# Two tiles summed wholly in TensorE's banks, and normalised between the last jobs of a third

**Trace summary.** The page is one execution under the profiler, slowest core; times in us unless marked ns, Lnnn a source line. Parts: engine busy times, 40 slices in busy tenths (PEclk is TensorE's granted clock), DMA queues, the critical chain, the costliest instruction groups (busy, mean ns, idle before and its releaser), DMA issues.

```text
span 2518.2 us, 24735 instructions
## 1 busy us (share of the span) xinstructions
PE 2182.6 (87%) x8724; PEld 1516.4 (60%) x8724; DVE 1533.6 (61%) x3535; ACT 616.6 (24%) x1767; POOL 961.6 (38%) x772
## 2 busy tenths in 40 slices
PE   8999999999988989999999978888332799999992
PEld 7778768846857866677688546757332644444440
DVE  0123311202436769899678676958988987666667
ACT  1233222103112122432111122011997800000000
POOL 0000000000004434555456665626888156654554
PEclk9989999999999998898999989899555899999996
DMA  5523344444338988898899999968889399999997
GB/s 177 162 91 99 119 142 151 151 150 139 118 125 292 315 286 290 277 331 296 303 400 399 378 367 326 338 200 311 280 312 325 119 364 396 410 409 409 409 409 283
DMA packets 296688, 683.53 MB, mean 271 GB/s; under 512 B 21234, under 2 KB 134130, under 8 KB 296308
## 3 DMA queue, kind: packets, MB, share of 16 engines
q0 software_dynamic: 110592, 402.70, 43.0%
q1 hardware_dynamic: 180192, 267.59, 30.8%
q10 hardware_dynamic: 5780, 11.66, 1.4%
HBM read 679.78 MB, written 2.10 MB: 271 GB/s over the span
## 4 chain that ended last, share of the span: by engine, by line
PE 43%; DVE 21%; DMA 16%; ACT 9%; POOL 6%; issue 5%; another core or an unknown queue 0%; DVEq 0%; ACTq 0%; SPq 0%; POOLq 0%
PE bank L652 40%; DMA SLOT<-in_peer_v,EI 8%; DMA SLOT<-in_peer_u,EI 7%; DVE SLOT L1818 6%; POOL SLOT L2379 6%; DVE ACC L1832 2%; PE bank L679 2%; ACT JK L2280 2%; ACT H L2280 2%; DVE X L1832 1%; DVE H L1749 1%; ACT H L2290 1%; ACT JK L2290 1%; ACT SPREAD L2302 1%; DVE PB L1342 1%
## 5 line engine op out<-in xcount | busy, mean ns | idle before, releaser
L2379 POOL DMA_INDIRECT SLOT<-in_peer_u,EI x512 | 666.8, 1302 | 1296.4 <-DVE EI L1733 795.0
L652 PE MATMUL bank<-HT,W 128*128 128x256 f32 x4032 | 917.6, 388 | 17.7 <-issue 7.2
L652 PEld LDWEIGHTS bank<-HT,W 128*128 128x128 f32 x4032 | 776.6, 194 | 137.6 <-issue 16.8
L1818 DVE CUSTOM_DVE_ANT_0 SLOT<-SLOT,H 128x1024 f32<-128x1024 f32 x384 | 453.5, 1220 | 56.6 <-DMA SLOT<-in_peer_u,EI 54.2
L2379 POOL DMA_INDIRECT SLOT<-in_peer_v,EI x256 | 294.6, 1151 | 237.8 <-DVE X L1832 94.7
L652 PE MATMUL bank<-H,SPREAD 128*128 128x512 f32 x680 | 305.9, 599 | 7.0 <-DMA H<-in_peer_v 6.6
L652 PEld LDWEIGHTS bank<-H,SPREAD 128*128 128x128 f32 x680 | 124.5, 190 | 182.9 <-issue 128.8
L1832 DVE SCALAR_TENSOR_TENSOR X<-SLOT,AA,X 128x1024 f32<-128x1024 f32 x128 | 164.4, 1284 | 78.5 <-DMA SLOT<-in_peer_v,EI 74.9
L1818 DVE CUSTOM_DVE_ANT_0 SLOT<-SLOT,ACC 128x1024 f32<-128x1024 f32 x128 | 154.8, 1222 | 65.7 <-DMA SLOT<-in_peer_u,EI 65.3
L1832 DVE SCALAR_TENSOR_TENSOR ACC<-SLOT,AA,ACC 128x1024 f32<-128x1024 f32 x128 | 164.1, 1282 | 19.2 <-DMA SLOT<-in_peer_v,EI 12.0
L652 PE MATMUL bank<-JK,SPREAD 128*128 128x512 f32 x344 | 156.1, 596 | 1.2 <-DMA JK<-in_peer_v 1.2
(11 more groups left out here) (319 smaller groups left out, 2229.6 us busy)
## 6 DMA issues: line engine op xcount, KB each, us to landing
W<-in_w_in SPq DMA_DIRECT2D x68, 1024.0 KB
W<-in_w_up SPq DMA_DIRECT2D x44, 1024.0 KB
H<-in_peer_v SPq DMA_DIRECT2D x85, 512.0 KB
JK<-in_peer_v SPq DMA_DIRECT2D x43, 512.0 KB
W<-in_w_down SPq DMA_DIRECT2D x20, 1024.0 KB
W<-in_peer_wq SPq DMA_DIRECT2D x16, 1024.0 KB
W<-in_w_o SPq DMA_DIRECT2D x8, 1024.0 KB
W<-in_w_out SPq DMA_DIRECT2D x8, 1024.0 KB
```

The lines of the kernel that those rows point to most:

```text
L652: return e.matmul(out, lhsT, rhs, start=start, stop=stop)
L1818: e.tensor_tensor_reduce(out=x, in0=x, in1=NORMED[t], scale=1.0, scalar=0.0, op0=ALU.mult, op1=ALU.add, accum_out=AA[t % 2][:, k:k + 1]).t ...
L2379: e.indirect_dma_start(out=SLOT_OF[s], out_offset=None, in_=a["peer_v_2"] if i >= P else a["peer_u_2"], in_offset=bass.IndirectOffsetOnAxi ...
```

**Starting point.**

- median of 3 runs: 2512.84 us (2512.03 to 2520.59)
- the profiled execution: 2519.99 us, span 2518.2 us
- busy, share of the span: TensorE 87%, VectorE 61%, GpSimd 38%, ScalarE 24%
- chain that ended last: PE 43%, DVE 21%, DMA 16%, ACT 9%, POOL 6%, issue 5%
- mean granted TensorE clock: 0.917

**Reference program.**

```python
u = jnp.take(u_tab, eb, axis=0)
a = jax.nn.gelu(jnp.einsum('td,thkd->thk', xb, u).astype(jnp.float32), approximate=False)
w = (gb * a).astype(xb.dtype)
vv = jnp.take(v_tab, eb, axis=0)
return jnp.einsum('thk,thkd->td', w, vv)
...
x = x + peer_ffn(h2, ...)
return rmsnorm(x, norm_f)      # x * rsqrt(mean(x*x) + EPS) * gain
```

**Modification.** The dense tiles' own values (`SUM`) are put into the four banks by a product with the identity, ahead of the 128 slabs, so that the banks hold the whole sum. ScalarE squares the banks directly and works out the root of the mean. VectorE no longer adds the banks to `SUM`; it scales them straight into `SUM`. These outputs stand among the last 14 jobs of tile 3: one ahead of them, the other four jobs later. In the mixer, the banks of heads 2 and 3 instead of head 3 alone stay held until the output projection is done. The declarations are cut from the diff.

```diff
-        steps += jobs[2] + [("out", t, 0, 3.0) for t in DENSE]
+        steps += jobs[2][:-LAST] + [("sums", t, 0, 0.0) for t in DENSE]
+        for t in DENSE:
+            steps.append(("out", t, 0, 3.0))
+            steps += [jobs[2][-LAST + n] for n in range(4 * DENSE.index(t), 4 * DENSE.index(t) + 4)]
+        steps += jobs[2][8 - LAST:]
         assert not spreads[0]
     assert not later
     return steps
...
@@ -1047,7 +1057,7 @@
                     w.wait_ge(*a_mix["oq", g, h])
                     w.wait_ge(*mix_in["con", g])
                     mm(pb[:, 0:T], ONE, OQ[g][h], True, True).then_inc(*p_mix.mark("on", g, h))
-                    if h < 3:
+                    if h < 2:
                         held.discard(bank_of["o", g, h])
 
                 def features(q):
@@ -1135,8 +1145,15 @@
                 sums = {}
                 for t in DENSE:
                     for half in range(2):
-                        sums[t, half], b = take(("sum", t, half), (d_exp, ("sum", t, half)))
+                        sums[t, half], b = take(("sum", t, half), (d_exp, ("out", t)))
                         held.add(b)
+
+                w.wait_ge(*d_qry["acc", 0])
+                for t in DENSE:
+                    for half in range(2):
+                        if t >= GB:
+                            w.wait_ge(*d_add["row", 1, "mix", t - GB, half])
+                        mm(sums[t, half][:, :], IDENT, SUM[t][:, half * 512:half * 512 + 512], True, False)
                 for n in range(P):
                     w.wait_ge(*rows_in[n % 3]["rows", n])
                     for j, t in enumerate(DENSE):
@@ -1145,7 +1162,7 @@
                             if n0 <= n < n1:
                                 for half in range(2):
                                     k = mm(sums[t, half][:, :], part[:, n - n0, :],
-                                           VROWS[n % 3][:, half * 512:half * 512 + 512], n == 0, n == P - 1)
+                                           VROWS[n % 3][:, half * 512:half * 512 + 512], False, n == P - 1)
                     k.then_inc(*p_wts.mark("rows", n))
 
             for t_small in ("cols", "fix"):
@@ -1782,12 +1799,19 @@
                         *d_wts.mark("half_u", t))
                     w.wait_ge(*d_wts["half_u", t])
                     e.tensor_copy(HALF[t], HALF_U[t]).then_inc(*d_wts.mark("half", t))
+                elif kind == "sums":
+                    pass
                 elif kind == "out":
+                    c = dense_col(t)
+                    w.wait_ge(*a_exp["ms", t])
+                    e.reciprocal(SS[:, c + 4:c + 5], SS[:, c + 3:c + 4]).then_inc(*d_exp.mark("rs", t))
+                    w.wait_ge(*d_exp["rs", t])
+                    w.wait_ge(*nf_in["nf"])
                     for half in range(2):
-                        x = SUM[t][:, half * 512:half * 512 + 512]
-                        w.wait_ge(*p_wts["rows", P - 1])
-                        e.tensor_tensor(x, x, ps("sum", t, half)[:, :], ALU.add).then_inc(*d_exp.mark("sum", t, half))
-                    out(t)
+                        at = slice(half * 512, half * 512 + 512)
+                        k = e.scalar_tensor_tensor(SUM[t][:, at], ps("sum", t, half)[:, :], SS[:, c + 4:c + 5], NF[:, at],
+                                                   ALU.mult, ALU.mult)
+                    k.then_inc(*d_exp.mark("out", t))
                 elif kind == "picked":
                     gw = GW[t % 2].rearrange("p (h j) -> p h j", h=8)
                     w.wait_ge(*d_exp["best", t, 6, "m2", 1])
@@ -2303,6 +2327,21 @@
                                ps("spread", t, q)[:, :].rearrange("p (t n) -> p n t", t=4)[:, n0:n1, :])
                 k.then_inc(*a_wts.mark("spread", t, q))
 
+            def sums(t):
+
+                c = dense_col(t)
+                w.wait_ge(*p_wts["rows", P - 1])
+                for half in range(2):
+                    e.activation(JK[:, half * 512:half * 512 + 512], ps("sum", t, half)[:, :], ACT.Square,
+                                 accum_out=SS[:, c + half:c + half + 1]).then_inc(*a_exp.mark("sq", t, half))
+                w.wait_ge(*a_exp["sq", t, 0])
+                e.activation(SS[:, c + 2:c + 3], SS[:, c:c + 1], ACT.Identity, bias=EPS, scale=1.0 / D).then_inc(
+                    *a_exp.mark("part", t))
+                w.wait_ge(*a_exp["part", t])
+                w.wait_ge(*a_exp["sq", t, 1])
+                e.activation(SS[:, c + 3:c + 4], SS[:, c + 1:c + 2], ACT.Sqrt, bias=SS[:, c + 2:c + 3],
+                             scale=1.0 / D).then_inc(*a_exp.mark("ms", t))
+
             def out(t):
                 spare = JK if t == 0 else SLOT_OF[0]
                 e.activation(spare, SUM[t], ACT.Square, accum_out=SS[:, 12:13]).then_inc(*a_exp.mark("sq", t))
@@ -2326,9 +2365,11 @@
                     out(t)
                 elif kind == "spread":
                     spread(t, i)
+                elif kind == "sums":
+                    sums(t)
                 elif kind == "out":
-                    w.wait_ge(*d_exp["sum", t, 1])
-                    out(t)
+                    w.wait_ge(*d_exp["out", t])
+                    e.dma_start(ov[t], SUM[t]).then_inc(*out_done[t].mark("out"))
 
             e.dma_start(FIX, con("ident", 258)).then_inc(*small_in.mark("fix"))
             e.dma_start(COLS, a["cols"]).then_inc(*small_in.mark("cols"))
```

More of the change, by code:

```diff
@@ L209 @@
 KEPT = 16
+LAST = 14
 def expert_steps(g):
@@ L595, in x_ready, with dense_col @@
                     "gf2": d_add["row", g, "mix", t, half]}[name]
+        def dense_col(t):
+            return 0 if t == DENSE[0] else 16
         def half_of(t, half):
```

**Estimate beforehand.** The prediction took the end of the program to be bound by VectorE and ScalarE: 9.8 us removed there, 3.0, 1.0 and 0.5 us added, -5.3 us in sum, for 2507.5 us, from 2500 to 2515.

**After the run.** New time over old: 0.9911, so faster.

| | before | after |
|---|---|---|
| median | 2512.44 us (8 runs, 2503.45 to 2520.59) | 2489.19 us (8 runs, 2483.03 to 2496.63) |
| ratio after / before | | 0.9911, 95% interval 0.9895 to 0.9926 |
| the profiled execution | 2519.99 us, span 2518.2 us | 2487.93 us, span 2486.1 us |
| mean granted TensorE clock | 0.917 | 0.923 |
| share of the chain: DVE, ACT | 21%, 9% | 24%, 2% |

The kernel became faster by 0.9%, by the ratio about 22 us (interval 19 to 26). The two profiled executions differ by 32 us, as the one of before lies 8 us above its median; so whole spans of the two traces are not subtracted here, and single stretches are.

A forecast was written before the change was run, and what follows sets the result against it.

The forecast's parts named there:

- The kept bank only alters the order of banks before the output projection; I give it no time.: Mixer, ahead of the output projection: holding one more bank only changes the order of banks, given no time.
- Makes TensorE wait for evictions: Second half's stages: altered bank order makes TensorE wait, costing more than the tail gives, 2519 us; slower given 0.05.
- Two normalisations and a table load taken out behind the last job: Program's end: two dense normalisations removed, 8.5 us, and the table load moved to idle ScalarE, 1.3 us; 9.8 us saved.
- Added on VectorE between jobs: VectorE in tile 3's last jobs: scaling four bank halves, about 1.5 us a pair, adds 3.0 us.
- The roots of the mean: ScalarE at the end: its sums ready some 6 us after TensorE ends, before VectorE asks near 2483.
- The sum: Whole change: -9.8 + 3.0 + 1.0 + 0.5 = -5.3 us.
- The identity products: TensorE: four products take some 3.6 us, eight records of about 0.45; slower VectorE jobs meanwhile cost about 1 us.
- the early stores: Program's end: the two early stores may hold up a gather, up to 0.5 us.

**Why the prediction was wrong.**

The forecast was 2507.5 us (2500 to 2515); the kernel took 2489.19. The main cause of the measured gain is the one line that the forecast gave no time: keeping the bank of the mixer's head 2, which took away two waits of TensorE. With that line alone the kernel before went from 2512.98 to 2496.07 us; with that line alone undone, the changed kernel took 2506.64 us, within 1 us of the forecast.

**The step that failed: "The kept bank only alters the order of banks before the output projection; I give it no time."** Banks are given out in rotation, and TensorE, when it takes one, waits for its last reader. The kernel takes the output projection's four banks, with their waits, ahead of its first product (`add_rows`). Followed through the kernel's code, the rotation gave it head 2's bank as the third of them before, and passes that bank over after. The reader of that bank is VectorE's product at L1616, queued behind 1.75 us reciprocals. TensorE stood 4.78 us in the first group and 6.63 us in the second. The step took a change of order for one without a price. The rows under the forecast all lie between 2440 and 2520 us, and the waits end at 704 and 1654 us; a timeline of the 20 us around the changed line shows the first. Nor is "order" the mechanism. With the new order of banks kept and only that wait put back by hand, the time was 2506.97 us, as without the kept bank.

**The wait costs more than its length.** Behind it the granted clock was 0.68 in the mean of 7.6 us in the first group: a part at 1.2 GHz, with a record every 0.85 us, and the rest at 2.4 GHz, with one every 0.43 us. The 64 records of the projection took 30.15 us against 27.98. By the rows of both groups 4.78 + (30.15 - 27.98) + 6.63 + (29.78 - 28.89) = 14.5 us, against 16 us measured with the kept bank alone (12 to 21). The Trainium skill's page "TensorE: Matmul & The Clock Gate", section "Loop structure matters more than you think", shows a loop in which a long wait ahead of every matmul lets it run cold, that is at the lower clock. The trace agrees for a single wait, with 0.68 behind it and 1.00 in the same stretch without it.

**"Makes TensorE wait for evictions" was named, with the wrong sign.** An eviction is the reading of a bank by another engine. As the strongest way to a slower kernel the prediction gave that the altered order of banks adds waits for evictions, for 2519 us. It took two such waits away. The Trainium skill's page "Perfetto Trace Analysis", section "Matmul Optimizations", advises to use all 8 PSUM banks (PSUM is the memory of TensorE's banks). Here the kernel that leaves one more bank out of the rotation until the projection is done is 16 us faster, as that bank was still to be read; the measurement decides.

**The end was right in its large terms.** Two normalisations and a table load taken out behind the last job, by forecast 9.8 us: from the last job to the end it was 16.0 us and is 6.2. Added on VectorE between jobs, by forecast 3.0 us: two outputs of 1.5 us. The roots of the mean that ScalarE works out for them were forecast some 6 us after TensorE's end; they are there 4.7 us after it (2448.7 to 2453.4), 3.6 us before they are wanted. The sum was -5.3 us; with the kept bank undone the change gave 6 us (2 to 11). Two small terms stay open. The identity products took TensorE the 3.6 us forecast, but what that cost the jobs, by forecast 1.0 us, was not measured. Nor was the 0.5 us for the early stores: from TensorE's end to the last job, VectorE waited 1.6 us for gathers in the changed kernel's profile and 1.4 us before. Both terms are smaller than the interval, so that the sum came out so close is partly luck.

**What to carry to other kernels.**

A bank that is free in the rotation is not a bank that is empty: when a product waits for an engine whose result it doesn't read, see whose bank it was given, and let it skip the one whose reader stands late in its queue. Another way, which no run tested, is to wait for a bank only ahead of the first product that writes it. Here head 2's bank was the third of four, and 16 of the 64 records come ahead of its first product. By 27.98 us for 64 they take 7.0 us, an estimate, which is longer than either wait. Read each line of a diff at its own place in the trace, the one-character line too: here it gave 16 of 22 us, and all the rest of the diff 6. Work put between jobs of a busy engine pays by what it takes out of the serial end (9.8 us) less what it adds to the queue (3.0 us).

**What the runs showed of the hardware.**

A wait of 4.78 us on TensorE was followed by records of the projection at 1.06 to 1.22 us instead of 0.59, for the first five, in the kernel before and with the wait put back by hand alike. In the second group the first four records took so long behind the wait of 6.63 us, and the first three took 1.00 to 1.06 us even without it. There TensorE had been busy for only 4.30 of the 6.40 us just ahead of the projection, at a granted clock of 0.93; in the first group it was 6.36 of 7.20 us, at 1.00. The window of the changed kernel at the start of the second group's projection:

```profile
1636.40:1643.00 6.60, 6.60 (x14) 2.87 (x13) 6.46 (x9) 0.98 (x2) 0.94 (x1) 0.81 0.56 202
```

So the wait of 6.63 us cost only 0.9 us more in clock there, while the shorter one of the first group cost 2.2 us: the clock was low at the start of the second group's projection without the wait too (0.81 in this window). That the gaps just ahead lowered it is likely, and not shown by a run.
